# GLA score tiles: two products of 64 query columns over all 128 keys

### What does this kernel compute?

```python
def _gla(q, k, v, g, s0, blk):                 # blk = 64
    G = jnp.cumsum(g.reshape(b, n, blk, h, dk), axis=2)
    g_last = G[:, :, -1]
    qg = q * jnp.exp(G)
    kg = k * jnp.exp(-G)
    a = jnp.einsum('bnihd,bnjhd->bnhij', qg, kg)
    a = jnp.where(jnp.tril(jnp.ones((blk, blk), bool)), a, 0.0)
    o = jnp.einsum('bnhij,bnjhe->bnihe', a, v)
    kd = k * jnp.exp(g_last[:, :, None] - G)
    ds = jnp.einsum('bnjhd,bnjhe->bnhde', kd, v)
    ...                                         # scan: S = exp(g_last) * S + ds
    o = o + jnp.einsum('bnihd,bnhde->bnihe', qg, s_in)
```

### What does the change do?

The first product now covers all 128 keys and only the first 64 queries. The second covers all 128 keys and the last 64 queries, from the buffer `kd`, which holds the carried keys of the first chunk and the plain keys of the second; a new vector of factors, `ef`, makes it so, and `kf` is adjusted so that `ks` keeps its values. Each head has three more small copies on VectorE in `decays`, and the start one more fill. The ninth tile's product keeps its shape.

```diff
+        ef = part(o0 + 1792 + 3 * NCK + NT, NCK)
...
-                    mm = pe.matmul(ps[0:r, t % 2, 0:r], kg[:, cols], qg[:, cols], start=True, stop=True)
+                    mm = pe.matmul(ps[0:r, t % 2, 0:CHUNK], kg[:, cols], qg[:, t * P:t * P + CHUNK],
+                                   start=True, stop=True)
                     if r == P:
-                        mm = pe.matmul(ps[0:CHUNK, t % 2, CHUNK:P], kd[:, t * P:t * P + CHUNK],
-                                       qg[:, t * P + CHUNK:(t + 1) * P], start=True, stop=True)
+                        mm = pe.matmul(ps[:, t % 2, CHUNK:P], kd[:, cols], qg[:, t * P + CHUNK:(t + 1) * P],
+                                       start=True, stop=True)
...
+            dve.memset(ef, 1.0).then_inc(tf_set, 1)
...
-                dve.tensor_copy(kf[:, 0:NCK - 1].rearrange("p (t c) -> p t c", c=2)[:, :, 0], e1)
+                for c in range(2):
+                    dve.tensor_copy(kf[:, 0:NCK - 1].rearrange("p (t c) -> p t c", c=2)[:, :, c], e1)
+                dve.tensor_copy(ef[:, 0:NCK - 1].rearrange("p (t c) -> p t c", c=2)[:, :, 0], e0)
+                dve.tensor_copy(ef[:, NCK - 1:NCK], elast[:, NCK - 1:NCK])
...
-                by_chunk(kd, kg, elast).then_inc(kd_done, 1)
+                by_chunk(kd, kg, ef).then_inc(kd_done, 1)
```

More of the change, by code:

```diff
@@ L243, in build_program @@
         etile = part(o0 + 1792 + 3 * NCK, NT)
-        restart = part(o0 + 1792 + 3 * NCK + NT, P)
-        assert o0 + 1792 + 3 * NCK + NT + P <= ARENA - 2 * TOK
+        ef = part(o0 + 1792 + 3 * NCK + NT, NCK)
+        restart = part(o0 + 1792 + 4 * NCK + NT, P)
+        assert o0 + 1792 + 4 * NCK + NT + P <= ARENA - 2 * TOK
         xc = part(6 * TOK, 1104)
@@ L1316, in _ @@
             dve.memset(kf, 1.0).then_inc(tf_set, 1)
-            dve.wait_ge(tf_set, 2)
+            dve.memset(ef, 1.0).then_inc(tf_set, 1)
+            dve.wait_ge(tf_set, 3)
             def log_gate(h, use):
```

### Where does the old version spend its time?

How to read it: one execution, slowest core, us unless ns; L and a number is a source line. 1 busy time by engine, 2 the same in 40 slices (tenths; PEclk the granted TensorE clock), 3 DMA queues, 4 the chain that set the end, 5 groups by cost and what they waited for, 6 DMA issues and landing times.

```text
span 1554.8 us, 24474 instructions
## 1 busy us (share of the span) xinstructions
PE 1506.1 (97%) x9622; PEld 1419.1 (91%) x9622; DVE 850.3 (55%) x1423; ACT 455.9 (29%) x808; POOL 514.3 (33%) x466
## 2 busy tenths in 40 slices
PE   6999999999989999999999999999999999999997
PEld 6997777778669999999999999999999999989996
DVE  6114767677785444734359111267687676784113
ACT  5111424333353222122134000215335152461002
POOL 4142111111102223323324323335455454535433
PEclk9999999999999999999999999999999999999998
DMA  5210010101001001100112332111111111122223
GB/s 192 85 62 28 28 44 27 43 13 43 28 16 37 31 32 47 44 33 30 38 41 70 99 112 98 56 56 55 55 41 55 55 55 42 55 73 95 83 83 115
DMA packets 29335, 89.20 MB, mean 57 GB/s; under 512 B 3600, under 2 KB 8784, under 8 KB 29264
## 3 DMA queue, kind: packets, MB, share of 16 engines
q1 hardware_dynamic: 19632, 64.27, 11.7%
q10 hardware_dynamic: 9632, 23.91, 4.8%
HBM read 76.64 MB, written 11.67 MB: 57 GB/s over the span
## 4 chain that ended last, share of the span: by engine, by line
PE 71%; DVE 2%; issue 1%; ACT 0%; ACTq 0%; DVEq 0%
PE ps L382 54%; PE ps L427 7%; PE ps L701 1%; PE ps L556 1%; PE ps L622 1%; PE ps L606 1%; PE ps L617 1%; PE ps L596 1%; DVE Yr L1377 1%; PE ps L593 1%; PE ps L591 1%; PE ps L526 0%; PE ps L488 0%; PE ps L516 0%; PE ps L504 0%
## 5 line engine op out<-in xcount | busy, mean ns | idle before, releaser
L382 PE MATMUL ps<-H,w_hi 128*128 128x364 f32 x2796 | 567.9, 331 | 16.8 <-DVE H L1165 12.4
L349 POOL CAST w_hi<-raw 128x512 fp32r<-128x512 f32 x226 | 182.0, 805 | 997.0 <-PE ps L382 605.2
L382 PEld LDWEIGHTS ps<-H,w_hi 128*128 128x128 f32 x2796 | 479.6, 189 | 19.8 <-issue 14.6
L382 PE MATMUL ps<-H,w_lo 128*128 128x364 f32 x1716 | 379.5, 330 | 0.0
L351 POOL TENSOR_TENSOR w_lo<-raw,w_hi 128x512 fp32r<-128x512 f32 x226 | 324.9, 1437 | 18.1
L382 PEld LDWEIGHTS ps<-H,w_lo 128*128 128x128 f32 x1716 | 300.1, 189 | 0.0
L556 PE MATMUL ps<-H,w_hi 128*128 128x364 f32 x672 | 143.8, 340 | 0.0
L382 PE MATMUL ps<-Yr,w_hi 128*128 128x364 f32 x636 | 140.9, 330 | 0.0
L901 ACT ACTIVATE arena<-arena,sm 128x256 f32<-128x256 f32 (+1 forms) x144 | 69.6, 484 | 211.8 <-DVE sm L1276 211.8
L427 PE MATMUL ps<-w_hi,H 128*128 128x256 f32 (+1 forms) x720 | 129.9, 282 | 1.4 <-ACT Y L859 0.8
L1514 DVE TENSOR_TENSOR arena<-ps,arena 128x1092 f32 (+1 forms) x15 | 19.4, 1295 | 199.3 <-PE ps L382 199.3
(11 more groups left out here) (202 smaller groups left out, 1816.1 us busy)
## 6 DMA issues: line engine op xcount, KB each, us to landing
raw<-weights SPq DMA_DIRECT2D x113, 512.0 KB, 3.2
arena<-xT ACTq DMA_DIRECT2D x15, 546.0 KB, 5.3
x_scratch<-arena ACTq DMA_DIRECT2D x8, 546.0 KB, 5.7
arena<-x_scratch ACTq DMA_DIRECT2D x8, 546.0 KB, 3.7
arena<-k_scratch ACTq DMA_DIRECT2D x8, 304.0 KB, 4.1
yT<-arena SPq DMA_DIRECT2D x2, 768.0 KB, 4.4
yT<-arena SPq DMA_DIRECT2D x2, 576.0 KB, 3.2
k_scratch<-Y ACTq DMA_DIRECT2D x2, 512.0 KB, 2.8
```

Source lines behind the costliest of these rows:

```text
L349: pool.tensor_copy(w_hi[:, s, cols], raw[:, s, cols]).then_inc(w_hi_done, 1)
L382: mm = pe.matmul(sets[st][:, c, 0:CW], lw[:, s, w], rx[:, k, c * CW:(c + 1) * CW], start=(first and n == 0 and m == 0), stop=(last and n = ...
```

### How long did it take before?

| | |
|---|---|
| measured, median of 3 | 1559.66 us |
| profiled execution, its own time | 1556.69 us |
| span of its trace | 1554.8 us |
| TensorE matmul busy | 1506.1 us (97%) |
| VectorE busy | 850.3 us (55%) |
| ScalarE busy | 455.9 us (29%) |
| GpSimd busy | 514.3 us (33%) |
| granted TensorE clock, mean | 0.994 |
| L591, 128 stationary by 128 moving columns | 64 instructions, 12.4 us busy |
| L593, 64 stationary by 64 moving columns | 64 instructions, 10.5 us busy |

### Did it help?

Change in run time: -0.43%.

The kernel after takes 1552.86 us (median of 6 runs, 1552.03 to 1553.32) against 1559.09 us before (median of 6), a ratio of 0.9957 with a 95% interval of 0.9944 to 0.9970. That is 6.2 us by the medians and 6.7 us by the ratio (4.7 to 8.7).

What follows compares the result with a forecast made beforehand. It took TensorE to bound the tiles: 0.57 us of score products becomes 0.44 us, saving 0.13 to 0.17 us a tile, 4.2 to 5.4 us over 32 tiles, giving 1555.1 us, range 1553.2 to 1557.6 us.

Steps and rivals of the forecast that it cites:

- the price of the two new products: In each tile, four instructions with 128 stationary and 64 moving columns cost 0.109 us each, 0.44 us, against 0.57 us before.
- TensorE sets the pace of a tile: In the tiles, TensorE issues matmuls without a gap and a tile repeats every 2.06 us.
- VectorE could follow a shorter one: In each tile, VectorE idles 0.56 us until the second score product, so it can follow a tile shorter by about that.
- the 64 stationary columns cause a break on entry and exit: In the two score products, 0.31 and 0.26 us, more than their columns explain, read as a break in TensorE's sequence.
- upper case: In each tile, up to 0.17 us saved if an instruction costs 0.10 us; 5.4 us over 32 tiles.
- all of the tiles' saving reaches the end: Projections run back to back before and after the tiles, so TensorE's 4.2 to 5.4 us should reach the end.
- the extra small copies cost TensorE nothing: Three extra small copies per head lie on VectorE during projections and cost TensorE nothing.
- The path to the slower side: In each tile, new products at 0.37 us a pair take 0.74 us, 0.17 us more; 1565 us; chance 0.05 slower by over 0.2%.
- the ninth tile's price: In the ninth tile, 64 moving against 128 stationary columns cost 0.37 us a pair, put down to alternating 64 and 128 rows.

### Why the direction was right and the size too small

The main cause of the gain is the stationary width. A product with 64 stationary columns between products with 128 breaks TensorE's sequence, and the change takes this break out of 32 tiles. It is shown by a kernel that had the new second product of 128 stationary columns but kept the first over all 128 queries: its tile took 1.83 us like that of the full change, against 2.06 us before, and the kernel's ratio to before was 0.9969 (0.9954 to 0.9983). With only the first product narrowed and the 64 stationary columns kept (a kernel that leaves out part of the scores), the tile still took 2.01 us and the ratio was 1.0004 (0.9994 to 1.0014). And with one more product of 64 stationary columns a tile took 2.18 us when it stood right behind the first one, but 2.51 us when the transpose of 128 stationary columns lay between them.

The forecast had this mechanism, but two terms of its sum were wrong: the price of the two new products was too high by 0.05 us a tile, and the slower transpose behind the 64-column product, 0.05 us a tile, was left at nothing. A third term, a wait at each head's start, was left out too and took back about 0.7 us; it is luck that this brought the time nearer to the forecast. Point by point:

- That TensorE sets the pace of a tile, and that VectorE could follow a shorter one, held: VectorE's wait for the scores fell from 0.56 us to 0.22 us in the tile read after the change, in some tiles to nothing, and the tiles stayed at 1.83 us. TensorE waits only at a head's start.
- That the 64 stationary columns cause a break on entry and exit held, as just said. The trace of before shows how: the load of the 64-column product started only with its own product (590.29 us), where after the change the load starts 0.06 us ahead of it, during the product before. A change from 128 to 68 stationary columns shows no such break in the same kernel, where the load started 0.11 us ahead of its product; no run put other widths in this place.
- The Trainium skill, TensorEngine Tiling (Array Packing), Tiling Modes, lists 128 rows by 64 columns as a configuration of its own and says under Key Properties that a change of mode drains TensorE. The traces agree, with 0.33 us for one more excursion in a tile; none of them shows the drain inside the array itself.
- The price of the two new products was the first term mis-sized. The forecast took 0.109 us for each of four instructions with 128 stationary columns, as a floor that 64 moving columns cannot go below, and so 0.44 us for the four, 0.13 us saved. The pair measured 0.39 us, 0.18 us less than the 0.57 us before. In one tile the four start at 587.72, 587.78, 587.89 and 588.00 us and the transpose at 588.11: three steps of 0.11 us, and one of only 0.06. Why the first step is short stays open. The forecast's 0.109 us came from 18 instructions in 1.96 us; two of these have 68 stationary columns, and the 1.96 us hold the tail of the last, but from the second on those with 128 columns do stand 0.11 us apart. That its upper case, 0.17 us saved with 0.10 us for each instruction, lies near the 0.18 us is luck: the steps are 0.11 or 0.06 us.
- The second term was left out: the break also slows what follows it. The transpose took 0.17 us behind the 64-column product and 0.115 us after the change, 0.05 us a tile. With it a tile saves 0.233 us, not 0.13 to 0.17 us, and 32 tiles would save 7.5 us.
- That all of the tiles' saving reaches the end missed a little. At each head's start the first state increment now waits for ScalarE's copy of the first transposed keys: one tile there takes 2.03 us instead of 1.83 in three heads and 1.96 us in the fourth, 0.7 us in all. What is left, about 6.7 us by the trace, is what was measured (6.2 us by the medians, 6.7 us by the ratio). This wait was read from the trace and not tried by an experiment.
- That the extra small copies cost TensorE nothing held: from the projection behind the first head's tiles to the second head's first score product took 583.04 - 505.95 = 77.09 us before and 583.35 - 506.24 = 77.11 us after.
- The path to the slower side, 64 moving columns costing 0.37 us a pair as in the ninth tile of a head, did not happen: the pairs took 0.17 and 0.22 us. The forecast put the ninth tile's price down to products of 64 and of 128 rows taking turns there, which the new products do not; no run tried whether that is the reason.

### What carries over to other kernels?

Among products with 128 stationary columns, a lone small product is cheaper with all 128 columns than with the 64 that it needs: here widening alone took 0.23 us off a tile of 2.06 us without moving a column less. A width of 68 did not break the sequence, so look at the loads in the trace before widening: here the sign of the break was a load that started only with its own product. Where small widths are needed, put products of the same width next to each other; the second in a row cost 0.12 us, the second apart 0.45 us. Read what an instruction costs from start to start, and include the instruction behind it.

### What did the hardware show that was not expected?

Narrowing the moving side hardly paid here, where 128 stationary columns are loaded for each instruction. With the new second product in place, the first product over 64 or over 128 queries gave the same tile, 1.83 us. Steady instructions with 128 stationary and 128 moving columns stand 0.11 us apart, and the two instructions of a product with 64 stationary columns, repeated in a row, added 0.12 us together, 0.06 us each. The Trainium skill, TensorE: Matmul & The Clock Gate, LDWEIGHTS, says that a load takes a time that goes by its columns, columns / 1.2 in ns; an estimate from that page is 107 ns for 128 and 53 ns for 64. The distances from start to start agree with both.

VectorE's scan of the next head's gate became longer in some tiles, 0.67 to 1.07 us instead of 0.42 us, with no cost at the end. The timelines of VectorE and of GpSimd in the kernel after:

```profile
585.60 0.67 DVE L1335 TENSOR_TENSOR_SCAN arena<-arena 128x128 f32<-128x128 f32 x1
...
587.43 0.87 DVE L1335 TENSOR_TENSOR_SCAN arena<-arena 128x128 f32<-128x128 f32 x1
...
589.26 1.07 DVE L1335 TENSOR_TENSOR_SCAN arena<-arena 128x128 f32<-128x128 f32 x1
```

```profile
584.71 1.27 POOL L352 TENSOR_TENSOR w_lo<-raw,w_hi 128x512 fp32r<-128x512 f32 x1
...
586.74 1.27 POOL L352 TENSOR_TENSOR w_lo<-raw,w_hi 128x512 fp32r<-128x512 f32 x1
...
588.78 1.27 POOL L352 TENSOR_TENSOR w_lo<-raw,w_hi 128x512 fp32r<-128x512 f32 x1
```

Each of the three scans began during a subtraction of GpSimd and ended 0.28 to 0.29 us after it (585.98 and 586.27, 588.01 and 588.30, 590.05 and 590.33). It looks as if the scan could go on only when GpSimd had ended; no run tried it. The Trainium skill, SBUF — State Buffer, Who interferes with whom, says that a VectorE instruction with two SBUF inputs contends with a GpSimd instruction that reads SBUF, and that the later one is blocked until the first has ended. The ends of the three scans agree with it. A change that shortens TensorE's tile moves the two engines against each other, and here there was enough slack.
